# Later square and scaling in the expert blocks, and a first gather on row numbers read from DRAM

## The chip, the cores and the metric

The kernel runs on one core of one Trainium2 chip. The metric is device time in microseconds (us) of one execution, the median of three. A profiled execution has its own time; durations below come from that one. The engines are PE (TensorE), DVE (VectorE), ACT (ScalarE), POOL (GpSimd) and SP (SyncE, which here only issues DMAs). POOL issues the indirect DMAs: gathers and scatters by row numbers that lie in SBUF.

## The reference

One decoder layer on 2048 tokens of 1024 numbers, all float32: RMSNorm and an input projection, two groups of attention heads, an output projection with a residual, then a mixture of experts, and a last RMSNorm. Only the experts matter here:

```python
n2 = rms_norm(x, norm2_g)            # x: tokens after attention and residual
# router: each token picks 1 of 4 groups, then 2 of the 8 experts in it, with two gates
h  = silu(xb @ w_gate[e]) * (xb @ w_up[e])      # 1024 -> 512, xb: rows of n2 of one expert
y  = h @ w_down[e]                              # 512 -> 1024
out[token] += gate * y                          # for both experts of a token
result = rms_norm(x + out, final_g)
```

There are 32 experts; how many tokens each gets depends on the data.

## The kernel before, in words

The program is a row of stages: input projection, attention, output projection with the router, and `experts` (the one that is changed). The router's stage leaves in DRAM the normalised rows (`n_scratch`), the sums so far (`acc_scratch`) and a list of slots (`slots_scratch`), three numbers for each: the token's row, its gate, and its row once more if this is the token's last expert (otherwise a row out of range, which a DMA skips). A block is up to 128 slots of one expert. Every expert has one **full block**, and before it a **small block** of 64 slots for each 64 tokens too many. On this input there are 32 full blocks and 15 small ones; they alternate or full blocks follow each other.

PE's order in a full block: the gate product `g_ps` (24 matrix products), the up product `u_ps` in two halves (`u_done` after each), with the transposes of the first half of the hidden rows in the middle of the second half (`turn_h`), the transposes of the next block's rows (`turn_x`), then the down product `y_ps`. The down product's first half waits for the first half of `hT` (`split_hT(b, 0)`), its second half for the second (`split_hT(b, 1)`). Between them lies `turn_h(b, 1)`. Products are made of high and low parts, so every weight is split: ACT copies its high part (`highs`, 12 pieces of 128x1024 for an expert), DVE subtracts for the low part (`lows`, 12 pieces). While expert e is worked on, ACT and DVE split the weights of e+1, in an order written out by hand in `full_block` of each engine. The raw pieces come over SP's queue, and SP waits for the low parts that free their place.

A small block works with 64 rows: ACT copies the partial sums out (`hid`, `u_part`), PE folds them (`fold_parts`), ACT takes the silu (`act_g`), DVE makes the hidden rows. The next block's rows are copied by `copy_xT`. At the end ACT scales one half of the sums (`y_part`) and DVE the other (`y`), by the gates in `own`.

Two side jobs run in every block. **The sum**: POOL's `add` scatters `y` of the block before into `acc_scratch` by the rows in `own`, with addition in the DMA. **The last norm**: `fetch_whole` gathers finished rows from `acc_scratch` into `whole`; in the next block ACT squares them (`square`, with the sum in `ss`), POOL makes the root (`normal_root`, outputs `var` and `rstd`), DVE scales them (`normalize`, output `final`), POOL stores them (`store`). `move_on` waits for the scatter to land, takes the new rows to fetch, and after it `own` gets this block's slots; the scaling of the block's results waits for that. `gather_ahead` fetches the rows of the block after next. POOL's order in a full block is `add`, `normal_root`, `aim_store`, `store`, `gather_ahead`, `move_on`, `own`, `fetch_whole`; in a small block `gather_ahead` comes before `move_on` and `store` after `own`.

At the entry POOL loads the whole list of slots in three DMAs of its own queue, then two small tables of padding rows, clears three tiles, waits for all five DMAs, takes the row numbers of block 0 out of the list (`gather(0)`), and gathers. PE spins on 40 transposes, transposes the gathered rows, spins on 16 more and begins with block 0.

Lines of the profile: `add` 1774, `normal_root` 1789 and 1792, `store` 1803, `gather` 1762 and 1766, `move_on` 1812, `own` 1845 (full) and 1827, 1831 (small), `fetch_whole` 1782, `square` 1903, `copy_xT` 1908, `copy_hT` 1913, full `hid` 1945, full `y` 1955, small `y_part` 1931, `highs` 1940, `lows` 1978, `split_hT` 1989, `normalize` 1996, `turn_x` 2063.

Of the kernel before, what the change touches and what calls it, by code (L numbers as in the profile page):

```python
# [1615 lines left out]
def experts(nc, sem, n2_d, acc_d, slots_d, empty_d, final_g, power, out, w_gate, w_up, w_down, ident, passed, wg, wu, starts, order, hi_ready,  # L1616
# [5 lines left out]
    with ExitStack() as ctx:  # L1622
        def sb(name, shape, dt=F32):
            return ctx.enter_context(nc.sbuf_tensor(name, shape, dt, align_bytes=boundary(shape)))
# [23 lines left out]
        pads = sb("pads6", [P, 3])  # L1648
        ss = sb("ss6", [P, 1])
# [26 lines left out]
        x_cleared = sem("p6_x_cleared")  # L1676
        y_scaled = sem("p6_y_scaled")
# [62 lines left out]
        with nc.Block() as block:  # L1740
            @block.sync
            def _(sp):
                sp.dma_start(g_bc[:, :], row_broadcast(final_g, D)).then_inc(g_in, 16)

# [9 lines left out]
            def _(pool):  # L1754
# [3 lines left out]

                def gather(b):
# [6 lines left out]
                    pool.indirect_dma_start(x[:, :], None, n2_d,  # L1766
                                            bass.IndirectOffsetOnAxis(ap=fetch[:, :], axis=0),
                                            bounds_check=SEQ - 1, oob_is_err=False).then_inc(x_in, 16)
# [68 lines left out]
                def full_block(b, e, replaced):  # L1837
# [3 lines left out]
                    store(b)  # L1841
                    if replaced:
                        gather_ahead(b)
                    move_on(b)
# [4 lines left out]
                listed = slots_d.rearrange("(p b) c -> p (b c)", p=P)  # L1849
                slot = slots[:, :, :].rearrange("p b c -> p (b c)")  # L1850
                SMALL = slice(3 * N_EXPERTS, None)
# [12 lines left out]
                pool.memset(whole[:, :], 0.0).then_inc(at_ready, 1)  # L1864
                pool.memset(final[:, :], 0.0).then_inc(at_ready, 1)
# [109 lines left out]
            def _(dve):  # L1975
# [68 lines left out]
                for k in range(EARLY_PIECES, PIECES):  # L2044
                    low(0, k)
# [255 lines left out]
```

## Time and profile before

| | |
|---|---|
| median of three runs | 2077.36 us (2075.55, 2077.36, 2087.81) |
| the profiled execution's own time | 2084.54 us, span 2082.6 us |
| PE busy | 1935.8 us, 93% of the span |
| DVE, ACT, POOL busy | 1344.3, 1166.8, 868.4 us (65%, 56%, 42%) |
| mean granted clock of PE | 0.971 of full speed |

The experts' stage fills the span from 1195 us on. Times in the rows below are us from the span's start. In a timeline row stand start, duration, engine, line, operation, what it writes and reads, and in brackets how long the engine sat idle before it and what ended that.

### The profile page before, as it was taken

The page shows a single profiled execution, that of the slowest core. Times are in us where ns is not written, and L with a number is a line of the kernel's source. Part 1 is how long each engine was busy: PE and PEld are TensorE (multiplying, and loading weights), DVE is VectorE, ACT ScalarE, POOL GpSimd, SP SyncE. Part 2 cuts the span into 40 slices and gives each one's busy share as a digit, 9 for nine tenths or more (in the row PEclk, how much of TensorE's full clock was granted, in tenths as well). Part 3 has the DMA queues.
Part 4 walks back from the last instruction along what each step waited for, and adds up shares of the span by engine and source line. Part 5 has one row for each costly group of instructions (what it writes and reads, how often), then busy time and mean ns, then how long its engine had stood idle before and what let it go on. Part 6 is the DMA issues. An engine that isn't in the chain of part 4 may idle for free. (4 is left out here: it accounts for less than half of the span.)

```text
span 2082.6 us, 39849 instructions
## 1 busy us (share of the span) xinstructions
PE 1935.8 (93%) x12329; PEld 1646.0 (79%) x12330; DVE 1344.3 (65%) x2479; ACT 1166.8 (56%) x2436; POOL 868.4 (42%) x1044
## 2 busy tenths in 40 slices
PE   7999999979999999989999679899999999999996
PEld 6888888867777787878878568788888888788885
DVE  5333333339888888845656559766777777787764
ACT  4211111128888889853333248666666667686763
POOL 3332222213656644431332335445454345344544
PEclk9999999979999999989999889999999999999998
DMA  7433334375363543224543569968878978987852
GB/s 224 147 122 122 121 121 123 114 187 151 107 189 98 131 112 92 69 72 152 166 167 126 209 197 368 359 219 295 288 267 289 361 243 292 364 300 288 287 196 71
DMA packets 230803, 406.35 MB, mean 195 GB/s; under 512 B 31201, under 2 KB 169057, under 8 KB 206480
## 3 DMA queue, kind: packets, MB, share of 16 engines
q1 hardware_dynamic: 201328, 352.08, 49.7%
q0 software_dynamic: 29376, 53.03, 9.6%
q8 instruction: 53, 0.87, 0.2%
q14 instruction: 46, 0.38, 0.1%
HBM read 345.83 MB, written 111.15 MB: 219 GB/s over the span
## 5 line engine op out<-in xcount | busy, mean ns | idle before, releaser
L747 ACT ACTIVATE prob<-score,nmax 128x512 f32<-128x512 f32 (+3 forms) x464 | 264.4, 580 | 24.7 <-DVE nmax L897 24.1
L65 PE MATMUL proj<-w_in_lo,n1T_hi 128*128 128x512 f32 (+1 forms) x640 | 242.8, 379 | 3.5 <-DVE w_in_lo L250 3.4
L897 DVE TENSOR_REDUCE nmax<-score 128x2 f32<-128x1024 f32 (+3 forms) x232 | 212.5, 920 | 39.9 <-PE score L945 38.4
L66 PE MATMUL proj<-w_in_hi,n1T_lo 128*128 128x512 f32 (+1 forms) x640 | 237.3, 371 | 0.0
L67 PE MATMUL proj<-w_in_hi,n1T_hi 128*128 128x512 f32 (+1 forms) x640 | 237.1, 371 | 0.0
L812 POOL TENSOR_SCALAR prob<-prob,scale,lam 128x512 f32<-128x512 f32 (+3 forms) x168 | 139.1, 840 | 152.7 <-DVE scale L884 143.1
L1774 POOL DMA_INDIRECT acc_scratch<-y,own x47 | 143.9, 3062 | 96.7 <-ACT y L1955 79.7
L269 DVE TENSOR_TENSOR cosx<-proj,rope_sb 128x512 f32<-128x512 f32 (+1 forms) x64 | 37.9, 592 | 213.2 <-PE proj L67 213.2
L1978 DVE TENSOR_TENSOR wd_lo<-raw_pieces,wd_hi 128x1024 fp32r<-128x1024 f32 x128 | 148.2, 1217 | 7.5 <-ACT wd_hi L1962 7.5
L764 ACT COPY aT<-aT_ps 128x512 f32<-128x512 f32 (+3 forms) x232 | 122.6, 528 | 51.0 <-PE aT_ps L962 49.1
L1978 DVE TENSOR_TENSOR wg_lo<-raw_pieces,wg_hi 128x1024 fp32r<-128x1024 f32 x124 | 146.9, 1218 | 5.3 <-ACT wg_hi L1940 3.9
L962 PE MATMUL aT_ps<-ident,prob 128*128 128x128 f32 x792 | 130.6, 280 | 18.7 <-DVE prob L903 14.9
L65 PE MATMUL u_ps<-wu_lo,xT 128*128 128x256 f32 x512 | 147.3, 288 | 0.0
L1978 DVE TENSOR_TENSOR wu_lo<-raw_pieces,wu_hi 128x1024 fp32r<-128x1024 f32 x124 | 145.8, 1216 | 0.0
L66 PE MATMUL u_ps<-wu_hi,xT 128*128 128x256 f32 x512 | 144.8, 283 | 0.0
L67 PE MATMUL u_ps<-wu_hi,xT 128*128 128x256 f32 x512 | 144.8, 283 | 0.0
L191 ACT CAST qkT<-qkt_ps 128x512 fp32r<-128x512 f32 (+1 forms) x62 | 31.3, 508 | 196.6 <-PE qkt_ps L424 189.6
L359 POOL TENSOR_TENSOR roped<-roped,cosx 128x512 f32<-128x512 f32 (+1 forms) x56 | 61.6, 1100 | 191.3 <-DVE roped L273 191.3
L65 PEld LDWEIGHTS proj<-w_in_lo,n1T_hi 128*128 128x128 f32 x640 | 121.4, 190 | 24.0 <-issue 3.9
L980 PE MATMUL o_ps<-v_sb,aT 128*128 128x128 f32 x1088 | 136.9, 277 | 1.7 <-ACT o_swa L779 1.6
L65 PE MATMUL y_ps<-wd_lo,hT 128*128 128x512 f32 x256 | 109.6, 428 | 31.1 <-DVE hT L1989 31.1
L67 PEld LDWEIGHTS proj<-w_in_hi,n1T_hi 128*128 128x128 f32 x640 | 121.4, 190 | 21.4
(305 smaller groups left out, 5532.9 us busy)
## 6 DMA issues: line engine op xcount, KB each, us to landing
raw_pieces<-in_w_down SPq DMA_DIRECT2D x64, 1024.0 KB, 9.7
raw_pieces<-in_w_gate SPq DMA_DIRECT2D x62, 1024.0 KB, 6.4
raw_pieces<-in_w_up SPq DMA_DIRECT2D x62, 1024.0 KB, 7.6
qk_scratch<-qkT SPq DMA_DIRECT2D x94, 256.0 KB, 2.4
xT_sb<-in_xT SPq DMA_DIRECT2D x16, 512.0 KB, 5.1
h<-in_x SPq DMA_DIRECT2D x16, 512.0 KB, 6.3
acc_scratch<-h SPq DMA_DIRECT2D x16, 512.0 KB, 3.0
n_scratch<-n SPq DMA_DIRECT2D x16, 512.0 KB, 5.5
```

The lines of the kernel that those rows point to most:

```text
L65: pe.matmul(out, hi, w_lo, start=first, stop=False)
L66: pe.matmul(out, lo, w_hi, start=False, stop=False)
L67: return pe.matmul(out, hi, w_hi, start=False, stop=last)
L359: pool.tensor_tensor(roped[:, s, head:head + heads, :], roped[:, s, head:head + heads, :], cosx[:, n % 2, 0:heads, :], ALU.add).then_inc(r ...
L747: act.activation(prob[:, n % RING, c, 0:w], score[:, n % BUFS, c, 0:w], ACT.Exp, bias=nmax[:, c, n:n + 1], accum_out=part[:, c, n:n + 1]). ...
L764: act.copy(aT[:, u % TURNED, 0:w], aT_ps[:, 0:w]).then_inc(aT_ready, 1)
L812: ins = pool.tensor_scalar(slot[:, 1, :], slot[:, 1, :], scale[:, 1, u:u + 1], lam[:, 5:6], ALU.mult, ALU.mult)
L897: dve.tensor_reduce(nmax[:, :, n:n + 1], score[:, n % BUFS, :, 0:w], AX.X, ALU.max, negate=True).then_inc(max_ready, 1)
L962: mm = pe.transpose(aT_ps[:, n * P:(n + 1) * P], prob[:, u % RING, c, b * P:(b + 1) * P], ident[:, :])
L980: mm = pe.matmul(o_ps[:, i % 2 * DV:(i % 2 + 1) * DV], aT[:, u % TURNED, b * P:(b + 1) * P], v[:, h % 2, j // P + b, :], start=(u == FIRST ...
L1774: pool.indirect_dma_start(acc_d, bass.IndirectOffsetOnAxis(ap=own[:, 0:1].bitcast(I32), axis=0), y[:, :], None, bounds_check=SEQ - 1, oob_ ...
L1978: dve.tensor_tensor(piece(LO, k), raw_piece(raw, k), piece(HI, k), ALU.subtract)\
```

## The change

In the blocks: `square` moves behind `copy_xT(b + 1)` (small) or behind `copy_hT(b, 0)` (full) on ACT; in the full block `normalize` moves on DVE from before `split_hT(b, 0)` to before `split_hT(b, 1)`, and pieces 3 and 4 of `lows` come ahead of `split_hT(b, 0)`; on POOL `gather_ahead` comes before `store` in the full block. At the entry: the slots of block 0 are loaded from DRAM by two small DMAs of POOL's queue straight into a new tile `entry`; the first gather goes by its row numbers; the whole list is loaded by SP's queue, after those two have landed; the padding tables are loaded after the first gather; `x` is cleared by DVE; PE's first spin is 32 transposes and waits for the two loads.

```diff
@@ sync
+                sp.wait_ge(first_in, 32)
+                sp.dma_start(slot[:, 0:3 * N_EXPERTS], listed[:, 0:3 * N_EXPERTS]).then_inc(slots_in, 16)
+                for half in range(2):
+                    sp.dma_start(slot[half * HP:(half + 1) * HP, SMALL], listed[HP:, SMALL]).then_inc(slots_in, 16)
                 for j in range(EARLY_PIECES // 2, PAIRS):
@@ gpsimd, full_block
                     aim_store(b)
-                    store(b)
                     if replaced:
                         gather_ahead(b)
+                    store(b)
                     move_on(b)
@@ gpsimd, entry
-                pool.dma_start(slot[:, 0:3 * N_EXPERTS], listed[:, 0:3 * N_EXPERTS]).then_inc(slots_in, 16)
-                for half in range(2):
-                    pool.dma_start(slot[half * HP:(half + 1) * HP, SMALL], listed[HP:, SMALL]).then_inc(slots_in, 16)
+                first_row = within(pool.value_load(order[0:1, 0:1], min_val=0, max_val=LISTED - 1))
+                low_from = ...   # 0 or HP, from small_count(pool, 1)
+                pool.dma_start(entry[HP:, :], entries[HP:, bass.ds(first_row, 1), :]...).then_inc(first_in, 16)
+                pool.dma_start(entry[0:HP, :], entries[bass.ds(low_from, HP), bass.ds(first_row, 1), :]...).then_inc(first_in, 16)
+                pool.memset(y[:, :], 0.0).then_inc(y_ready, 1)
+                pool.tensor_tensor(fold[:, :], ident[:, 0:HP], ident[:, HP:], ALU.add).then_inc(fold_ready, 1)
+                pool.wait_ge(x_cleared, 1)
+                pool.wait_ge(first_in, 32)
+                pool.sem_inc(passed, 1)
+                send_gather(entry[:, 0:1].bitcast(I32))
                 for padding in (own, pads):
                     pool.dma_start(padding[:, :], ...).then_inc(own_free, 16)
-                pool.memset(x[:, :], 0.0).then_inc(x_cleared, 1)
-                pool.memset(y[:, :], 0.0).then_inc(y_ready, 1)
-                pool.tensor_tensor(fold[:, :], ident[:, 0:HP], ident[:, HP:], ALU.add).then_inc(fold_ready, 1)
-                pool.wait_ge(own_free, 32)
-                pool.wait_ge(slots_in, 48)
-                pool.wait_ge(x_cleared, 1)
-                gather(0)
+                pool.sem_inc(fetch_ready, 1)
                 pool.memset(whole[:, :], 0.0).then_inc(at_ready, 1)
                 pool.memset(final[:, :], 0.0).then_inc(at_ready, 1)
+                pool.wait_ge(own_free, 32)
...
                 pool.sem_inc(own_ready, OWN_STEPS)
+                pool.wait_ge(slots_in, 48)
                 pool.wait_ge(x_in, 16)
                 gather(1)
@@ scalar, small_block
                     act.copy(u_part[:, 0:HALF], u_ps[:, 0, 0:HALF]).then_inc(part_out, 1)
-                    square(b)
...
                     copy_xT(b + 1)
+                    square(b)
@@ scalar, full_block
                     act.activation(hid[:, :], g_ps[:, :], ACT.Silu).then_inc(silu_ready, 1)
-                    square(b)
                     highs(3, 4, 5)
                     copy_hT(b, 0)
+                    square(b)
                     highs(6)
@@ vector, full_block
                     hidden(b, 0)
-                    normalize(b)
+                    lows(3, 4)
                     split_hT(b, 0)
                     hidden(b, 1)
-                    lows(3, 4, 5)
+                    lows(5)
+                    normalize(b)
                     split_hT(b, 1)
@@ vector, entry
+                dve.memset(x[:, :], 0.0).then_inc(x_cleared, 1)
@@ tensor, entry
-                pe.wait_ge(fold_ready, 1)
-                spin(pe, y_ps[:, 0, 0:P], ident[:, :], 40)
+                pe.wait_ge(first_in, 32)
+                spin(pe, y_ps[:, 0, 0:P], ident[:, :], 32)
                 turn_x(0)
                 spin(pe, y_ps[:, 0, 0:P], ident[:, :], 16)
+                pe.wait_ge(fold_ready, 1)
```

## Rows read from the trace of the kernel before

**Rows 1.** Busy time by stage, the blocks: PE, PEld, DVE, ACT, POOL; clock; DMA.

```profile
1222.00:2050.00 828.00, 788.23 (x4675) 688.80 (x4675) 623.52 (x693) 570.36 (x709) 398.43 (x474) 0.99 0.81 287
```

**Rows 2.** Waits in the blocks: who for whom, us in total, times, longest.

```profile
PE y_ps L65 <- DVE hT L1989: 31.1, 46, 2.7
PE g_ps L2081 <- ACT y_part L1927: 7.6, 5, 2.6
...
PEld y_ps L65 <- DVE wu_lo L1978: 30.8, 30, 1.1
...
ACT y_part L1931 <- POOL own L1831: 53.1, 11, 6.1
ACT sq L1903 <- DMA whole<-acc_scratch,whole_at: 48.1, 29, 4.5
```

**Rows 3.** Timeline of the entry, POOL and PE.

```profile
1195.28 0.59 POOL L1852 DMA_DIRECT2D slots<-slots_scratch  x1 [6.49 <-POOLq L1138]
...
1211.06 0.19 POOL L1762 COPY fetch<-slots 128x1 int32 x1 [9.98 <-DMA pads<-in_empty]
1212.16 1.11 POOL L1766 DMA_INDIRECT x<-n_scratch,fetch  x1 [0.92 <-POOL fetch L1762]
...
1216.55 1.97 PE L2063 MATMUL xT_ps<-ident,x 128*128 128x128 f32 x8 [8.88 <-DMA x<-n_scratch,fetch]
...
1221.58 0.78 PE L65 MATMUL g_ps<-wg_lo,xT 128*128 128x512 f32 x1
```

**Rows 4.** DMA issues of the entry: KB each, median us to landing.

```profile
slots<-slots_scratch POOLq DMA_DIRECT2D x2, 720.0 KB, 10.5
...
slots<-slots_scratch POOLq DMA_DIRECT2D x1, 48.0 KB, 5.9
```

**Rows 5.** Line 1766, the 48 gathers of rows, whole run.

```profile
DMA to landing us min/median/max: 3.4/8.4/10.2
```

**Rows 6.** Timeline of three full blocks, ACT and POOL: from square to square.

```profile
1228.20 1.05 ACT L1903 ACTIVATE sq<-whole 128x1024 bf16<-128x1024 f32 x1
...
1246.93 1.05 ACT L1903 ACTIVATE sq<-whole 128x1024 bf16<-128x1024 f32 x1
...
1252.17 1.06 POOL L1803 DMA_INDIRECT out<-final,final_at  x1 [2.22 <-DVE final L1996]
...
1254.80 1.13 POOL L1766 DMA_INDIRECT x<-n_scratch,fetch  x1 [0.88 <-DMA acc_scratch<-y,own]
...
1257.31 1.02 POOL L1782 DMA_INDIRECT whole<-acc_scratch,whole_at  x1 [0.68 <-issue]
...
1267.13 1.06 ACT L1903 ACTIVATE sq<-whole 128x1024 bf16<-128x1024 f32 x1 [1.36 <-DMA whole<-acc_scratch,whole_at]
```

**Rows 7.** Timeline of the second full block, DVE and PE.

```profile
1249.94 1.28 DVE L1996 SCALAR_TENSOR_TENSOR final<-whole,rstd,gf_bc 128x1024 f32<-128x1024 f32 x1 [0.29 <-POOL rstd L1792]
...
1253.79 2.35 DVE L1978 TENSOR_TENSOR wu_lo<-raw_pieces,wu_hi 128x1024 fp32r<-128x1024 f32 x2
...
1256.61 0.49 PE L65 MATMUL y_ps<-wd_lo,hT 128*128 128x512 f32 x1 [0.47 <-DVE hT L1989]
```

**Rows 8.** Timeline of a small block, POOL and ACT.

```profile
1382.64 0.18 POOL L1789 TENSOR_TENSOR var<-ss,power 128x1 f32<-128x1 f32 x1 [3.15 <-ACT sq L1903]
...
1385.20 1.02 ACT L1908 CAST xT<-xT_ps 128x1024 fp32r<-128x1024 f32 x1 [0.50 <-PE xT_ps L2063]
...
1389.70 0.18 POOL L1831 COPY own<-pads 64x2 int32<-64x2 int32 x1 [0.17 <-POOL own L1827]
```

**Rows 9.** Timeline of the last full block, ACT.

```profile
2055.29 1.06 ACT L1903 ACTIVATE sq<-whole 128x1024 bf16<-128x1024 f32 x1 [0.53 <-DMA whole<-acc_scratch,whole_at]
...
2058.60 0.37 ACT L1913 CAST hT<-g_ps 128x256 fp32r<-128x256 f32 x1 [2.16 <-PE g_ps L2071]
```

**Rows 10.** The chain of waits, its end: start us, us, what.

```profile
2063.68 4.20 DMA x<-acc_scratch,own
```

**Rows 11.** Line 1774, the 47 scatters: duration in ns, smallest, median, largest.

```profile
L1774 POOL DMA_INDIRECT acc_scratch<-y,own x47: 1586/2332/7558, 1222.2 to 2052.2; - x47
```

More of the change, by code:

```diff
@@ L1648, in experts @@
         pads = sb("pads6", [P, 3])
+        entry = sb("entry6", [P, 3])
         ss = sb("ss6", [P, 1])
@@ L1676, in experts @@
         x_cleared = sem("p6_x_cleared")
+        first_in = sem("p6_first_in")
         y_scaled = sem("p6_y_scaled")
@@ L1743, in _ @@
                 sp.dma_start(g_bc[:, :], row_broadcast(final_g, D)).then_inc(g_in, 16)
+                listed = slots_d.rearrange("(p b) c -> p (b c)", p=P)
+                slot = slots[:, :, :].rearrange("p b c -> p (b c)")
+                SMALL = slice(3 * N_EXPERTS, None)
+                sp.wait_ge(first_in, 32)
+                sp.dma_start(slot[:, 0:3 * N_EXPERTS], listed[:, 0:3 * N_EXPERTS]).then_inc(slots_in, 16)
+                for half in range(2):
+                    sp.dma_start(slot[half * HP:(half + 1) * HP, SMALL], listed[HP:, SMALL]).then_inc(slots_in, 16)
                 for j in range(EARLY_PIECES // 2, PAIRS):
@@ L1757, in within, with send_gather @@
                                               "an expert has at most SEQ tokens, so at most SLOT_BLOCKS blocks")
+                def send_gather(at):
+                    pool.indirect_dma_start(x[:, :], None, n2_d,
+                                            bass.IndirectOffsetOnAxis(ap=at, axis=0),
+                                            bounds_check=SEQ - 1, oob_is_err=False).then_inc(x_in, 16)
                 def gather(b):
@@ L1765, in gather @@
                     pool.sem_inc(passed, 1)
-                    pool.indirect_dma_start(x[:, :], None, n2_d,
-                                            bass.IndirectOffsetOnAxis(ap=fetch[:, :], axis=0),
-                                            bounds_check=SEQ - 1, oob_is_err=False).then_inc(x_in, 16)
+                    send_gather(fetch[:, :])
                 def add(b):
@@ L1847, in full_block @@
                     fetch_whole(b)
-                listed = slots_d.rearrange("(p b) c -> p (b c)", p=P)
-                slot = slots[:, :, :].rearrange("p b c -> p (b c)")
-                SMALL = slice(3 * N_EXPERTS, None)
-                pool.dma_start(slot[:, 0:3 * N_EXPERTS], listed[:, 0:3 * N_EXPERTS]).then_inc(slots_in, 16)
-                for half in range(2):
-                    pool.dma_start(slot[half * HP:(half + 1) * HP, SMALL], listed[HP:, SMALL]).then_inc(slots_in, 16)
+                entries = slots_d.rearrange("(p b) c -> p b c", p=P)
@@ new lines, in _ @@
+                first_row = within(pool.value_load(order[0:1, 0:1], min_val=0, max_val=LISTED - 1))
+                low_from = nc.s_assert_within(((small_count(pool, 1) + (HP - 1)) >> 6) * HP, 0, HP, skip_runtime_bounds_check_because=
+                                              "a count of at most SMALL_BLOCKS gives 0 or 1")
+                pool.dma_start(entry[HP:, :], entries[HP:, bass.ds(first_row, 1), :].rearrange("p b c -> p (b c)")).then_inc(first_in, 16)
+                pool.dma_start(entry[0:HP, :], entries[bass.ds(low_from, HP), bass.ds(first_row, 1), :].rearrange("p b c -> p (b c)"))\
+                    .then_inc(first_in, 16)
```

## The prediction

> **What bounds the kernel now.** The busy time by stage comes first. In the 828 us of the blocks PE is busy for 788.23, at a clock of 0.99 [rows 1]. So 40 us are idle PE, and about 1% of 828, 8 us, is lost to low clock: 48 us is the most that the moves inside the blocks can give. Next, PE's waits say where the 40 us lie: 31.1 us in 46 waits of the down product for `hT` from DVE, 7.6 us in five waits of the late fold for `u_part` from ACT [rows 2]. Of the 46, 30 have low parts of the weights just ahead on DVE (30 waits of the weight load for `wu_lo`) [rows 2]; these stand before the second half of the down product. Last, what makes ACT and DVE late: ACT sat 48.1 us, 29 times, in front of `square` until fetched rows landed [rows 2]; behind it in ACT's order stand the copies for `hT`, and in a small block the silu and the second `u_part`. The entry is a chain of its own: POOL's first DMA starts at 1195.28, the first gather at 1212.16 after 9.98 us of idle for a padding table, queued behind the whole list; PE starts on the rows at 1216.55 and on block 0 at 1221.58 [rows 3].
>
> **The entry.** Removed from the path: the list (two parts of 720 KB that landed 10.5 us after issue) [rows 4] and the padding tables behind it. Added: two register reads (no row shows them alone; 0 to 2 us, I take 1, since all that POOL does between the end of its wait and the fetch copy is short), two small loads of 0.59 us issue each [rows 3]; their landing is unseen. From above the 48 KB part bounds it, 5.9 us beside the rest of the list [rows 4], from below the fastest gather, 3.4 us [rows 5]; I take 4, nearer the small end, as 1.5 KB moves. So `first_in` comes at 1195.3 + 1 + 0.6 + 4 = 1201, the gather is issued at 1201.5. Alone it took 1216.55 - 1212.16 = 4.4 us [rows 3]; now the list on SP's queue and the raw weights run beside it, as in the blocks, where the median is 8.4 and the worst 10.2 [rows 5]. I take 7: PE has its rows at 1208.5, **8 us earlier**. Ends: 1204.5 (12 earlier) and 1214 (2.5 earlier). Under it lie PE's 32 spins: at the 0.25 us of the cold transposes (1.97 for eight [rows 3]) they take 8 us from 1201, to 1209 at most, level with the gather. The two clears and the fold on POOL lie under the loads' landing; the clear of `x` on DVE, about as long as a POOL copy of the tile, lies in time in which DVE has nothing else. On SP the three list loads stand ahead of the raw pieces of expert 1 and wait for 1201; those pieces are used only in the second half of block 0. The second gather now waits for the list, due at 1201 + 10.5 = 1212, and for the padding that is queued behind the first gather; issued near 1215 it lands by 1224 at 8.4, and PE wants it when the up product of block 0 is done, some 12 of a block's 18.3 us (below) after the first product at 1213.5. It just fits; one or two us may be lost there.
>
> **The full blocks.** ACT's `square` moves from right after the silu to after `copy_hT(b, 0)`. In the last block, where no weights are split, that copy ends at 2058.97, and the square would have begun at 2055.29 - 0.53 = 2054.76 without its wait [rows 9]; the copy hangs on PE there, as it does in the other blocks. So the square moves 4.2 us later, and most of the 48.1 us of waiting (1.7 each) fits under that. But the rows also come later, since the fetch hangs on the square of the block before: 1246.93 square, 1257.31 fetch, 1267.13 next square, a **loop of 20.2 us** [rows 6], while an undisturbed block takes 18.73 (1228.20 to 1246.93) [rows 6], 0.47 of it a wait for `hT` [rows 7], so 18.3 at PE's own pace. Putting the gather before the store shortens the loop: POOL idled 2.22 us before the store [rows 6], and the gather with its copy, 1253.23 (end of the store) to 1255.93, is 2.7 us. So the gather fills that idle time and the loop becomes about 20.2 - 2.0 = 18.2, equal to PE's pace. That balance is what the stage's gain depends on.
>
> On DVE, what stood between the two halves of `hT` was three low parts of 1.15 each (2.35 for two) [rows 7], 3.5; now one and the scaling, 1.15 + 1.28 = 2.4 [rows 7]. With 3.5 the shown wait was 0.47 [rows 7]; 2.4 is 1.1 less, which leaves PE 0.6 to spare, so the 30 waits of the second half should go unless the scaling itself waits for the root. Ahead of the first half DVE gets 2.3 us of low parts for 1.28 of scaling plus its wait; PE's margin there is about 1 us, so this costs nothing where DVE was on time and gains where it had waited for the root. Moved low parts free their raw places no later than before, so SP's queue keeps its pace. I give the 46 waits 24 of their 31 us back.
>
> **The small blocks.** The silu and the second `u_part` no longer stand behind the square: 7 of the 7.6 us. Low clock follows several of these stalls; I take 3 of the 8 us back. What gets late is POOL: the root now waits for the square behind `copy_xT`, which ends at 1386.22; with 1.2 for the square the root starts at 1387.5 instead of 1382.64 [rows 8]. From there to `own` it was 7.2 us, of which 3.4 were waits for PE and for the scatter, so `own` comes near 1391.8 for 1389.88 [rows 8], 2 us later, and with it ACT's `y_part`, DVE's `y`, and on ACT the first `highs` of the next full block. By my count their slack there is used up, not exceeded; I charge 2 us for the 15 of them. Stage: 24 + 7 + 3 - 2 = **32 us**.
>
> **The tail.** The last full block has no `highs` to hide behind. Its square moves from 2055.29 to 2058.97 [rows 9], and with it root, scaling, store, `own` and the last gather of sums, on which the end hangs (2063.68, 4.20 us) [rows 10]: **3.7 us lost**.
>
> **Sum.** -8 - 32 + 3.7 = -36.3. The profiled execution took 2084.54, so 2048; it lies 7.2 above the median of 2077.36, and from that I forecast **2041 us**.
>
> **Rivals.** 1. The loop gives it back: if the fetch lands as much later as the square is moved (scaling late on DVE, store late, fetch late), the second half of `hT` waits for the scaling instead of for low parts. For it: the new loop of 18.2 has no slack against 18.3. Against: full blocks rarely follow each other more than three times, and a small block resets it. Then the stage gives only the fold and clock, 10: 2077 - 8 - 10 + 4 = 2063.
>
> 2. POOL is shut out by DVE. The scatters took 1.6 to 7.6 us, median 2.3 [rows 11], and the long ones lie where DVE ran low parts back to back. The changed DVE order has fewer gaps. If half of the 47 blocks get 2 us more on POOL's chain from square to fetch, the loop is over 20 us again and the stage gives nothing beyond the fold: 2077 - 8 - 7 + 4 = 2066. The Trainium skill speaks for it: "SBUF — State Buffer", section "Who interferes with whom", says that a DVE instruction with two SBUF inputs contends with a GpSimd instruction that reads SBUF, and one waits for the whole of the other. The trace agrees in part: 7.6 us at worst, yet the median scatter of 2.3 us ran beside such low parts too.
>
> 3. **Slower**: the late `own`. Place: ACT's `y_part` at the end of each small block, already idle for `own` 53.1 us in 11 waits [rows 2]. What is beyond the slack passes to the next block's `highs`, its silu, `hT`, and PE, 15 times. To be 21 us slower than before it must add 21 + 36 = 57 to the forecast, 3.8 us in each small block; at 4.5 us each it gives 2041 + 67 = 2108. For it: my count leaves no slack. Against: it needs twice the delay that I find.
>
> 4. The entry does not pay: the first gather is slowed by the list, or the second gather is late, and the 8 us are gone: 2049.
>
> **How the numbers follow.** Forecast 0.70, rival 1 0.10, rival 2 0.06, rival 3 0.05, rival 4 0.09. The low end is all of the 48 us with the entry's 12 and the tail's loss: 2077 - 56 = 2021, taken as 2022; the high end is rival 1, 2063. About 1% (21 us) is what a measurement here can tell from no change, so faster means below 2056.6: the forecast's case but for its upper end, rival 4, and a bit of rival 1: 0.79. Rivals 1 and 2 give most of 0.15 for the same, rival 3 and a rest 0.06 for slower.
>
> **What would show it.** Right: block 0's first product near 1213; waits for `hT` under 10 us and hardly any at the late fold; the wait before `square` a third of 48.1; square to fetch in a full block near 8.5 us instead of 10.4; last gather of sums some 4 us later against the last down product. Wrong: DVE's scaling waiting long for the root, with PE's waits for the second half of `hT` still there (rivals 1 and 2); or ACT's `y_part` waiting well over 53.1 + 2 x 15 = 83 us and the first half of `hT` late after each small block (rival 3).

## The result and the profile after

The changed kernel takes **2062.29 us** (2059.87 to 2064.01) where the kernel before takes 2076.45 us (2074.87 to 2087.81) beside it: a ratio of 0.9922, interval 0.9895 to 0.9950. It is faster by 14 us, 0.8%, where faster by over 1% had the chance of 0.79; 2041 was forecast, and 2062 lies at the upper edge of the range. Its profiled execution took 2059.87 us with a span of 2058.2; before it was 2084.54 and 2082.6. So from trace to trace 24.4 us of span went, where the sum said 36.3.

The stage of the blocks, as in [rows 1]:

```profile
1222.00:2030.00 808.00, 787.14 (x4712) 693.73 (x4711) 621.89 (x694) 562.33 (x709) 432.66 (x476) 0.99 0.83 294
```

20.9 us of 808 are idle PE now, where 39.8 of 828 were. The clock is 0.99 of the full 2.4 GHz as before. PE works on the same products with half of its holes; the next rows say which holes went, and which are new. Waits of the blocks, as in [rows 2]:

```profile
PE g_ps L2088 <- DVE hid L2017: 15.6, 14, 3.0
PE y_ps L65 <- DVE hT L2004: 4.5, 9, 0.8
...
ACT y_part L1946 <- POOL own L1843: 82.6, 15, 5.5
ACT y L1970 <- POOL own L1857: 37.5, 29, 2.4
...
ACT sq L1918 <- DMA whole<-acc_scratch,whole_at: 22.2, 20, 2.7
```

The wait for `hT` fell from 31.1 us to 4.5, the one at the late fold from 7.6 to nothing, ACT's wait before `square` from 48.1 to 22.2. In their place stands a wait that was not there: the transposes of the hidden rows (`turn_h`, line 2088) for DVE's `hid`, 15.6 us in 14 waits. There are 15 small blocks, and ACT's wait for `own` at their end is 82.6 us in 15. One of them, on POOL, ACT, DVE and PE, as in [rows 8]:

```profile
1341.21 1.06 ACT L1918 ACTIVATE sq<-whole 128x1024 bf16<-128x1024 f32 x1 [1.46 <-DMA whole<-acc_scratch,whole_at]
...
1342.45 0.19 POOL L1801 TENSOR_TENSOR var<-ss,power 128x1 f32<-128x1 f32 x1 [7.26 <-ACT sq L1918]
...
1347.66 0.18 POOL L1843 COPY own<-pads 64x2 int32<-64x2 int32 x1 [0.17 <-POOL own L1839]
...
1347.88 1.11 ACT L1946 ACTIVATE y_part<-y_ps,own 64x1024 f32<-64x1024 f32 x1 [5.51 <-POOL own L1843]
...
1349.02 1.29 DVE L2038 SCALAR_TENSOR_TENSOR y<-y_ps,own,y_part 64x1024 f32<-64x1024 f32 x1 [4.31 <-ACT y_part L1946]
1350.34 3.50 DVE L1993 TENSOR_TENSOR wg_lo<-raw_pieces,wg_hi 128x1024 fp32r<-128x1024 f32 x3
1353.87 0.42 DVE L2017 TENSOR_TENSOR hid<-hid,u_ps 128x256 f32<-128x256 f32 x1
...
1354.35 0.44 PE L2088 MATMUL g_ps<-ident,hid 128*128 128x128 f32 x2 [1.77 <-DVE hid L2017]
```

Read it downward. The square stood 1.46 us for its rows, and root and `own` on POOL wait for the square. `own` at 1347.84 releases ACT's `y_part`, that releases DVE's `y`, behind it DVE has three low parts to make, and only then `hid`, without a gap: 6.45 us from `own` to the end of `hid`. PE was there 1.77 us before its transposes.

The same chain stands in the other small blocks. From the square's end to `own` POOL takes 5.4 to 5.5 us in all 15, which is why ACT's 15 waits are all 5.5. The square waited for its rows in nine of them, 11.5 us in all, and in these PE's wait for `hid` is the square's wait and 0.3 us more. In five blocks the square did not wait, and PE waited 0.22 to 0.25 us; in the last not at all. So 11.5 of the 15.6 us are late rows, passed on whole.

From one square to the fetch that hangs on it, in a full block, as in [rows 6]:

```profile
1321.40 1.06 ACT L1918 ACTIVATE sq<-whole 128x1024 bf16<-128x1024 f32 x1 [0.20 <-DMA whole<-acc_scratch,whole_at]
...
1326.36 1.09 POOL L1769 DMA_INDIRECT x<-n_scratch,fetch  x1 [0.87 <-DVE final L2011]
...
1330.51 1.85 POOL L1794 DMA_INDIRECT whole<-acc_scratch,whole_at  x1
```

9.1 us where it was 10.4; the gather stands in the time in which POOL had idled before the store. Over the 31 full blocks that have a block behind them the mean is 9.1 us where it was 10.7. The rows then land 9.3 us after the fetch where they landed after 8.4, so that square to landing takes 18.4 us instead of 19.1. The entry, as in [rows 3]:

```profile
1199.86 6.07 PE L59 MATMUL y_ps<-ident 128*128 128x128 f32 x32 [10.97 <-DMA entry<-slots_scratch]
...
1218.54 0.48 PE L65 MATMUL g_ps<-wg_lo,xT 128*128 128x512 f32 x1
```

Block 0 begins 3.0 us earlier than before, not 8. The DMAs issued there say why, as in [rows 4] (KB each, median us to landing):

```profile
raw_pieces<-in_w_down SPq DMA_DIRECT2D x2, 1024.0 KB, 13.0
slots<-slots_scratch SPq DMA_DIRECT2D x2, 720.0 KB, 7.5
...
entry<-slots_scratch POOLq DMA_DIRECT2D x2, 0.8 KB, 2.4
x<-n_scratch,entry POOLq DMA_INDIRECT x1, 12.9
```

The two small loads landed after 2.4 us (4 were assumed), but the gather behind them took 12.9 (7 were assumed, and 10.2 at worst). At the other end, as in [rows 9]:

```profile
2031.28 1.06 ACT L1918 ACTIVATE sq<-whole 128x1024 bf16<-128x1024 f32 x1
...
2044.24 1.23 DVE L2069 TENSOR_TENSOR x<-x,y 128x1024 f32<-128x1024 f32 x1 [7.54 <-DMA x<-acc_scratch,own]
```

The last square stands behind `copy_hT` and the last addition waits 7.54 us for its rows; it was 3.52 before: 4.0 us lost at the tail.

### The profile page after: what moved, and what is told of

It is laid out like the page before. It is cut to its first block and busy times, and to the rows that moved or that the text cites. A ratio compares the mean times of both kernels' runs of the same rounds, so it can differ in the third digit from the quotient of the medians.

```text
span 2058.2 us, 39811 instructions
## 1 busy us (share of the span) xinstructions
PE 1929.2 (94%) x12321; PEld 1645.5 (80%) x12322; DVE 1342.1 (65%) x2480; ACT 1159.6 (56%) x2436; POOL 895.4 (44%) x1041
## 5 line engine op out<-in xcount | busy, mean ns | idle before, releaser
L897 DVE TENSOR_REDUCE nmax<-score 128x2 f32<-128x1024 f32 (+3 forms) x232 | 212.4, 919 | 39.8 <-PE score L945 38.4
L269 DVE TENSOR_TENSOR cosx<-proj,rope_sb 128x512 f32<-128x512 f32 (+1 forms) x64 | 37.9, 592 | 213.6 <-PE proj L67 213.6
L1993 DVE TENSOR_TENSOR wg_lo<-raw_pieces,wg_hi 128x1024 fp32r<-128x1024 f32 x124 | 146.3, 1220 | 11.8 <-ACT wg_hi L1955 11.2
L962 PE MATMUL aT_ps<-ident,prob 128*128 128x128 f32 x792 | 130.6, 280 | 18.3 <-DVE prob L903 14.4
L66 PEld LDWEIGHTS proj<-w_in_hi,n1T_lo 128*128 128x128 f32 x640 | 121.6, 190 | 18.6
L980 PEld LDWEIGHTS o_ps<-v_sb,aT 128*128 128x128 f32 x1088 | 128.2, 192 | 4.0 <-ACT o_swa L779 3.7
```

The lines of the kernel that those rows point to most:

```text
L66: pe.matmul(out, lo, w_hi, start=False, stop=False)
L269: dve.tensor_tensor(cosx[:, slot, 0:heads, :], src, cos.to_broadcast([P, heads, HD]), ALU.mult)
L897: dve.tensor_reduce(nmax[:, :, n:n + 1], score[:, n % BUFS, :, 0:w], AX.X, ALU.max, negate=True).then_inc(max_ready, 1)
L962: mm = pe.transpose(aT_ps[:, n * P:(n + 1) * P], prob[:, u % RING, c, b * P:(b + 1) * P], ident[:, :])
L980: mm = pe.matmul(o_ps[:, i % 2 * DV:(i % 2 + 1) * DV], aT[:, u % TURNED, b * P:(b + 1) * P], v[:, h % 2, j // P + b, :], start=(u == FIRST ...
L1993: dve.tensor_tensor(piece(LO, k), raw_piece(raw, k), piece(HI, k), ALU.subtract)\
```

## Experiments

Two readings of the missing 12 us (36.3 less 24.4) stood against each other. **Two mis-sized terms**: the first gather and the late `own` of the small blocks each cost what the rows show, and each can be had back. **The loop**: PE is held to the pace of square, root, gather, store, `own`, fetch, landing, square, and what is saved in one place is waited for in another. Each run was compared with the kernel before on the same chip, so ratios are what is set side by side; the changed kernel itself, run twice more, had 0.9895 and 0.9877.

**Which half of the change pays.** One kernel has the new entry and the old blocks, one the new blocks and the old entry.

```diff
# e1_entry: in the blocks square, normalize, lows and gather_ahead in their old places
# e2_blocks: at the entry the list on POOL's queue, gather(0) from it
```

> The entry of the change alone, the blocks in the order of before. Theory (the entry is worth little, since the first gather lands 12.9 us after its issue beside 1.5 MB of list and 2 MB of raw weights): block 0 begins near 1218.5 instead of 1221.6, the waits in the blocks stay at 31 us for hT and 8 us at the late fold, the time is 3 us below before (0.998 to 0.999). Rival (the entry carries most of the 14 to 16 us that the change gained): 0.993 to 0.994.

> The moves in the blocks alone, with the entry of before. Theory: waits for hT fall from 31 to about 5 us, the late fold's to 0, and some 15 us of new waits of PE stand in front of the transposes of hid in full blocks that follow a small one; the tail's last gather of sums costs 4 us; 10 to 13 us below before (0.994 to 0.995). Rival (entry): no more than 3 us below before (0.998 to 1.000).

Measured: e1 2088.70 us, ratio 0.9993 (0.9971 to 1.0016); e2 2064.99 us, ratio 0.9885 (0.9856 to 0.9915). The blocks carry the whole gain; of the entry the interval leaves 6 us at most, so 3 may be in it and 8 are not. The waits of e1 and then of e2:

```profile
PE y_ps L65 <- DVE hT L2004: 40.9, 48, 2.7
PE g_ps L2097 <- ACT y_part L1942: 5.4, 3, 2.5
...
ACT sq L1918 <- DMA whole<-acc_scratch,whole_at: 58.6, 34, 4.5
```

```profile
PE g_ps L2072 <- DVE hid L2002: 16.4, 15, 2.9
PE y_ps L65 <- DVE hT L1989: 4.1, 9, 0.5
...
ACT y_part L1931 <- POOL own L1831: 82.7, 15, 5.5
```

With the old order the waits for `hT`, for the late fold and at the square stay, whatever the entry does (the sum of the first is even larger than before); the new wait for `hid` and ACT's longer one for `own` come with the block moves alone.

**What delays the first gather.** In e3 the raw pieces of expert 1 wait on SP until the gather has landed; in e9 the list waits too; in e12 the raw pieces wait for the list as well.

```diff
# e3_raw_wait
+                sp.wait_ge(x_in, 16)
                 for j in range(EARLY_PIECES // 2, PAIRS):   # raw pieces
# e9_both_wait: e3, and ahead of the list
-                sp.wait_ge(first_in, 32)
+                sp.wait_ge(x_in, 16)
# e12_list_then_raw: as e9, but ahead of the raw pieces
+                sp.wait_ge(slots_in, 48)
```

> The changed kernel, with one more wait on SP: the raw pieces of expert 1 are loaded only when the rows of block 0 have landed (the list still goes beside the gather). Theory (the raw pieces' 2 MB slow the gather): it lands 6 to 9 us after its issue instead of 12.9, block 0 begins 4 to 7 us earlier, and the time is as much below the changed kernel, 0.989 to 0.991 of before. Rival (the list alone is enough, or the late issue comes from POOL's 1.99 us of descriptors under DVE's low parts): landing over 11 us, block 0 near 1218, the changed kernel's 0.992.

> The changed kernel with both the list and the raw pieces of expert 1 loaded only when the rows of block 0 have landed. Theory (the list beside it is what slows the first gather): it lands 4.5 to 5.5 us after its issue instead of 12.9, block 0 begins 7 to 8 us earlier, and the time is 5 to 8 us below the changed kernel, if the later list doesn't hold up the second gather. Rival (the gather is slow by itself after the entry loads, or the second gather gives it back): landing over 8 us, or PE's first wait for rows of block 1 takes over 4 us; within 3 us of the changed kernel.

> The changed kernel, with the list loaded when the rows of block 0 have landed, and the raw pieces of expert 1 when the list has. Theory (in the run in which both went at once after the first gather, the second gather came late because list and raw pieces shared the engines): block 0 begins 9 us earlier counted from PE's first spin, the list lands in 4 to 5 us instead of 7.9, PE's wait for the rows of block 1 falls from 6.1 us to under 2, and the time is 5 to 9 us below the changed kernel. Rival (the second gather waits for POOL's own work between the two, or the raw pieces now come too late for block 0): PE waits 3 us or more for rows or weights in blocks 0 and 1, and the time is within 4 us of the changed kernel.

Measured: e3 2061.41 us (ratio 0.9870, 0.9841 to 0.9899), e9 2065.01 (0.9902, 0.9877 to 0.9928), e12 2064.26 (0.9871, 0.9844 to 0.9898); in the group of e12 the changed kernel itself took 2065.05. The gather landed after 10.7 us in e3, where 6 to 9 were expected, and after 5.2 in e9. PE and POOL in e9:

```profile
1200.90 5.92 PE L59 MATMUL y_ps<-ident 128*128 128x128 f32 x32 [11.14 <-DMA entry<-slots_scratch]
1207.00 1.09 PE L2081 MATMUL xT_ps<-ident,x 128*128 128x128 f32 x8 [0.18 <-DMA x<-n_scratch,entry]
...
1218.22 0.18 POOL L1777 COPY fetch<-slots 128x1 int32 x1 [7.30 <-DMA slots<-slots_scratch]
...
1228.29 1.97 PE L2081 MATMUL xT_ps<-ident,x 128*128 128x128 f32 x8 [6.08 <-DMA x<-n_scratch,fetch]
```

The cause is shown: with nothing beside it the gather hides under the spins, and block 0's first product follows the first spin by 9.6 us instead of 18.7. It does not pay: 6.08 of these 9 us are waited for in block 0 itself, since the second gather needs the list, and the list now starts later: POOL waits 7.30 us for it. In e12, with the raw pieces held back too, the parts of 720 KB still landed after 7.7 us (4 to 5 were expected) and PE waited 5.7 us for the rows of block 1 (under 2 were expected), so the raw pieces are not what makes the second gather late. The remaining 3 us are not to be seen in the medians.

**How much the late `own` of the small blocks can give back.** Four other orders of the small block or of the store, and one other scatter:

```diff
# e4_own_first: small block on POOL
-    add, normal_root, aim_store, gather_ahead, move_on, own, store, fetch_whole
+    add, aim_store, move_on, own, normal_root, gather_ahead, store, fetch_whole
# e7_own_mid
+    add, normal_root, aim_store, move_on, own, gather_ahead, store, fetch_whole
# e5_small_old: small block on ACT, square back in its old place
                     act.copy(u_part[:, 0:HALF], u_ps[:, 0, 0:HALF]).then_inc(part_out, 1)
+                    square(b)
...
                     copy_xT(b + 1)
-                    square(b)
# e6_pool_old: full block on POOL, the store ahead of the gather again
+                    store(b)
                     if replaced:
                         gather_ahead(b)
-                    store(b)
# e8_plain_scatter: add(b) without compute_op=ALU.add (leaves out the sum over a token's two experts)
```

> The changed kernel, with POOL's order in a small block made: scatter, aim_store, move_on and own, and only then the root, gather_ahead, store and fetch, so that own no longer waits for the late square. Theory (own is late because POOL's order puts it behind the root and the gather): ACT's wait for own in y_part falls from 82.6 us to 50 or less, the 15.6 us of PE's waits for hid fall under 4, the late fold stays free of waits, and the time is 8 to 12 us below the changed kernel, 0.986 to 0.989 of before. Rival (own is late because the scatter lands late): y_part still waits over 75 us, PE's waits for hid stay over 12 us, 0.991 to 0.993.

> The changed kernel, in small blocks with the gather_ahead behind own instead of ahead of move_on (the root stays early). Theory (own waits for POOL's gather, 2.7 us): y_part's wait falls from 82.6 us to 50 or less, PE's waits for hid under 6 us, 6 to 12 us below the changed kernel. Rival (own waits for the scatter, which lands just then): y_part's wait falls by less than 20 us, and POOL's own wait for the scatter takes the place of the gather; the fetch comes later by what of the gather no longer fits under that wait; between 4 us below and 8 us above the changed kernel.

> The changed kernel with the square of the small blocks back in its old place, ahead of the silu. Theory (the late square makes own late, own makes hid late): ACT's wait for own in y_part falls to about 55 us, PE's waits for hid fall under 5 us, the late fold and the silu wait again (5 to 8 us of PE); the time is 3 to 8 us below the changed kernel. Rival (own is late because the scatter lands 13 us after its issue, wherever the square stands): y_part still waits 70 us or more, PE's waits for hid stay over 12 us and the fold's come on top: 5 to 9 us above the changed kernel.

> The changed kernel with POOL's store ahead of gather_ahead again in full blocks. Theory (the loop from square to square is near PE's pace, and the gather before the store is what keeps it there): from square to the next fetch of whole it takes 10 us or more instead of near 8.5, the waits before the square rise from 22 us to over 50, DVE's scaling waits longer for the root, PE's waits for hT rise from 4 to over 20 us; 15 to 30 us above the changed kernel. Rival (the later square alone hides the fetch, the order on POOL is free): within 4 us of the changed kernel.

> The changed kernel with the scatter of y writing its rows instead of adding them, which leaves the sum over a token's two experts out of the computation. Theory (PE's waits for hid come from own, and own from the scatter, which lands 13 us after its issue): if the plain scatter lands sooner by 3 us or more, ACT's wait for own in y_part falls from 82.6 us by as much for each of the 15 small blocks as POOL's gather in front of own allows (2 us or less), PE's waits for hid fall from 17.5 to 8 us or less, and the time is 5 to 12 us below the changed kernel. Rival (own comes when POOL's root and gather are through, and the scatter has landed long before): own and hid as in the changed kernel, time within 3 us of it. If the plain scatter lands no sooner, the run tells nothing of either.

> The changed kernel once more, as the measure for three variants of it on the same chip. Both theories: 2060 to 2066 us, executions within 4 us of each other; PE waits near 16 us for hid and near 4 us for hT.

Measured, with the changed kernel at 2061.58 (ratio 0.9895, 0.9862 to 0.9928) beside e5, e6 and e7:

| kernel | us | ratio to before | against the changed kernel |
|---|---|---|---|
| e4_own_first | 2122.09 | 1.0155 (1.0122 to 1.0189) | +57 (against e2 beside it) |
| e7_own_mid | 2101.47 | 1.0085 (1.0054 to 1.0115) | +40 |
| e5_small_old | 2097.68 | 1.0065 (1.0043 to 1.0086) | +36 |
| e6_pool_old | 2084.33 | 1.0000 (0.9976 to 1.0024) | +23 |
| e8_plain_scatter | 2061.03 | 0.9891 (0.9860 to 0.9922) | none, by the ratio |

e4 and e7 bring `own` earlier (ACT waits 59.9 and 67.6 us for it instead of 82.6), and both lose. In e4:

```profile
PE y_ps L65 <- DVE hT L2004: 43.8, 19, 6.0
PE g_ps L2088 <- DVE hid L2017: 18.2, 11, 3.8
...
ACT sq L1918 <- DMA whole<-acc_scratch,whole_at: 75.8, 25, 7.3
...
POOL whole_at L1824 <- DMA acc_scratch<-y,own: 119.3, 15, 9.1
```

POOL waits 8 us in each small block for the scatter to land, with root, gather, store and fetch queued behind that wait; DVE's scaling and with it `hT` come late, and `hid` is no better. In e7 the same wait is 33.3 us in 14, `hid` falls to 7.0 us in 5, and `hT` rises to 40.5 in 18. In the small blocks of e4 and e7 the fetch is issued 11.5 and 10.6 us after the square (9.0 in the changed kernel) and its rows land 6.9 and 6.7 us after that (3.4): the chain from square to square has itself become longer. In e5 `own` comes early (ACT waits 23.9 us in 5 for it), and the rows come late:

```profile
PE g_ps L2098 <- ACT y_part L1942: 40.8, 13, 5.1
...
ACT sq L1918 <- DMA whole<-acc_scratch,whole_at: 74.2, 22, 7.1
...
ACT y_part L1946 <- POOL own L1843: 23.9, 5, 6.3
```

The square now waits in front of the silu and the second `u_part`, and the late fold costs 40.8 us, more than the 7.6 of before: a full block squares later now, so its fetch is issued later, and a square in the old place of a small block meets rows that are still on their way. So the small block's move is needed by the full block's move. In e6 the loss has the size that was expected and another place:

```profile
PE g_ps L2088 <- DVE hid L2017: 29.4, 29, 2.2
PE y_ps L65 <- DVE hT L2004: 6.1, 12, 0.6
...
ACT y L1970 <- POOL own L1857: 81.2, 31, 3.6
```

The square's wait stays at 27.3 us and `hT` at 6.1; what is late is `own` of the full blocks behind the store, ACT stands at `y` for it (81.2 us where it was 37.9), and `hid` is late 29 times instead of 14. e8 shows what sets `own` in the changed order: the scatter without addition landed after 9.7 us instead of 11.5 (medians), and ACT's wait stayed at 82.5 us in 15. It is POOL's own order behind the late square, not the scatter. PE's wait for `hid` was 12.9 us there, with 18.8 us of waits before the square.

**The tail.** In e10 the last block alone squares and scales in the old places; e11 is e9 and e10 together.

```diff
                     act.activation(hid[:, :], g_ps[:, :], ACT.Silu).then_inc(silu_ready, 1)
+                    if not replaced:      # the last block
+                        square(b)
...
                     copy_hT(b, 0)
-                    square(b)
+                    if replaced:
+                        square(b)
...                                           # normalize(b) on DVE in the same way
```

> The changed kernel with square and scaling of the last block alone in their old places. Theory (the late square of the last block delays the last gather of sums, on which the end hangs): DVE's wait for that gather falls from 7.5 us to about 3.5, and the time is 3 to 4 us below the changed kernel. Rival (the end hangs on something else): no difference beyond 1 us.

> e9_both_wait and e10_tail together. Theory: their gains add up, 8 to 12 us below the changed kernel, 2050 to 2054 us. Rival: what the entry gains is lost to the first blocks, 2058 us or more.

Measured: e10 2063.65 us (ratio 0.9901, 0.9870 to 0.9932), e11 2060.94 (0.9896, 0.9866 to 0.9927). The last addition waits 5.3 us for its rows in e10 instead of 7.5; 2 us in a median that moves by 3 between groups cannot be told, and nothing adds up in e11.

**Is the wait for `hid` the loss, or does the loop hold PE anyway?** After the runs above the tally of two mis-sized terms was in doubt: each way to an earlier `own` cost more than it gave, but each also moved the fetch or the square. e13 leaves POOL's order alone and takes ACT out of the chain: in a small block ACT copies its half unscaled without waiting for `own`, DVE adds the halves, waits for `own`, and scales. e14 is e13 with the edits of e12 and e10.

```diff
-                    act.wait_ge(own_ready, (b + 2) * OWN_STEPS)
-                    act.activation(y_part[HP:P, :], y_ps[0:HP, ...], ACT.Copy, scale=own[0:HP, 1:2])
+                    act.copy(y_part[HP:P, :], y_ps[0:HP, ...])
...
-                    dve.scalar_tensor_tensor(out=y[HP:P, :], in0=y_ps[HP:P, ...], scalar=own[HP:P, 1:2], in1=y_part[HP:P, :], ...)
+                    dve.tensor_tensor(y_part[HP:P, :], y_ps[HP:P, ...], y_part[HP:P, :], ALU.add)
+                    dve.wait_ge(own_ready, (b + 2) * OWN_STEPS)
+                    dve.tensor_scalar(y[HP:P, :], y_part[HP:P, :], own[HP:P, 1:2], None, ALU.mult)
```

> The changed kernel, in small blocks with ACT's copy of the partial sums no longer scaled, so that it waits for no own; DVE adds the other half, waits for own in its place, and scales. Theory (PE's waits for hid come from ACT being held in front of the next block's highs until own is there): ACT's 82.6 us of waiting for own in small blocks are gone, PE's waits for hid fall from about 16 us to under 5 us, and the time is 6 to 12 us below the changed kernel. Rival (DVE, which then waits for own itself and only after it does the next block's low parts, holds hid as before; or the scatter's time does): PE's waits for hid stay over 10 us, the time is within 4 us of the changed kernel.

> e13_act_free and e12_list_then_raw together, and square and scaling of the last block in their old places. Theory: the gains add up, 12 to 22 us below the changed kernel, 2040 to 2050 us. Rival: the chain from square to square takes up what PE gains, 2055 us or more.

> The changed kernel again, as the measure for three variants of it on the same chip: 2058 to 2066 us, PE's waits for hid near 16 us.

Measured: e13 2081.25 us (ratio 0.9957, 0.9937 to 0.9977), e14 2081.44 (0.9952, 0.9933 to 0.9972), the changed kernel beside them 2065.05 (0.9877, 0.9850 to 0.9905). The waits of e13:

```profile
PE y_ps L65 <- DVE hT L2003: 29.9, 19, 3.2
PE g_ps L2089 <- DVE hid L2016: 3.1, 3, 1.3
...
ACT sq L1919 <- DMA whole<-acc_scratch,whole_at: 62.5, 30, 4.5
...
DVE y L2041 <- POOL own L1844: 24.3, 15, 1.9
```

and a small block with the full block behind it:

```profile
1341.89 1.06 ACT L1919 ACTIVATE sq<-whole 128x1024 bf16<-128x1024 f32 x1 [0.29 <-DMA whole<-acc_scratch,whole_at]
...
1349.34 3.50 DVE L1992 TENSOR_TENSOR wg_lo<-raw_pieces,wg_hi 128x1024 fp32r<-128x1024 f32 x3
...
1349.56 1.91 POOL L1816 DMA_INDIRECT out<-final,final_at  x1 [1.04 <-issue]
1351.77 1.96 POOL L1795 DMA_INDIRECT whole<-acc_scratch,whole_at  x1 [0.30 <-issue]
...
1358.17 1.06 ACT L1919 ACTIVATE sq<-whole 128x1024 bf16<-128x1024 f32 x1 [3.11 <-DMA whole<-acc_scratch,whole_at]
```

The same two steps of POOL in the changed kernel, in the small block shown above:

```profile
1348.88 1.02 POOL L1815 DMA_INDIRECT out<-final,final_at  x1 [1.04 <-issue]
1350.21 1.03 POOL L1794 DMA_INDIRECT whole<-acc_scratch,whole_at  x1 [0.30 <-issue]
```

Two things follow. The wait for `hid` falls from 18.2 us to 3.1, though `own` comes no earlier and DVE waits 24.3 us for it: the chain from `own` to `hid` has become 1.7 us shorter, since `y_part` is gone from it and `y` takes 0.75 us instead of 1.29. And the kernel is 16 us slower, because the rows of the next square come later. In the changed kernel a small block's fetch is issued 9.0 us after its square, the rows land 3.4 us after that, and ACT comes to the next square after 14.2 us; none of these squares waits more than 0.1 us. In e13 the fetch is issued after 9.8 us and the rows land 5.9 us after that (means of 15), 15.7 us in all, and ACT, which comes 1.3 us earlier, waits in 14 of 15 blocks. Even at its old time it would have waited. Behind that square stand the root, DVE's scaling and the second half of `hT`; the wait for `hT`, 5.3 us in the changed kernel beside it, is 29.9. What changed on POOL is in the rows: with the shorter chain DVE's low parts begin 0.8 us after `own` instead of 2.5, and store and fetch, which began ahead of them and now begin among them, take 1.9 and 2.0 us instead of 1.0 each, in 14 of the 15 blocks. Why the rows take 1.5 us more to land after the longer issue is not settled.

## Why the prediction was wrong

From trace to trace, where the forecast had −36.3 and the span shows −24.4:

| step | forecast | measured |
|---|---|---|
| entry | −8 | −3.0 |
| waits for `hT` | −24 | −26.6 |
| late fold | −7 | −7.6 |
| late `own` of the small blocks | +2 | +15.6 (wait for `hid`) |
| tail | +3.7 | +4.0 |
| clock, and what no wait holds | −3 | −6.8 (the rest) |

Of the rest 5.8 us are PE's own: from the first product of the blocks to the last it was busy for 805.2 us before and 799.4 after, with 4776 records of its operations in either trace. The granted clock stood at half (1.2 GHz) for 13.6 us of that time before and for 10.2 after, which makes 1.7 us by estimate; the other 4 are open.

**Entry: the failed step is "I take 7".** The gather was priced by the gathers in the blocks [rows 5], which run beside steady weight loads. At the entry 1.5 MB of list and 2 MB of raw pieces are issued in the same moments as the gather, and it took 12.9, more than the worst of 10.2. e3 and e9 show that this is the cause, and the list the larger part of it: 2.2 us go with the raw pieces, another 5.5 with the list. The last sentence of that paragraph, that the second gather "just fits", fails as soon as the first is fast: it gave back 6 us in e9. Rival 4 named both, at a chance of 0.09; e1 bears it out.

**Full blocks: the waits were right, the loop was not.** `hT` was forecast under 10 and is 4.5, and the fold is gone; the square's wait was forecast at a third of 48.1 and is 22.2. The failed step is "the loop becomes about 20.2 - 2.0 = 18.2". The 20.2 was one block's; over the 31 full blocks with a block behind them, square to landing became 0.7 us shorter (19.1 to 18.4), not 2.0: the fetch is issued 1.6 us sooner after the square, but the rows land 0.9 us later after the fetch, 0.6 of it because POOL takes longer to issue it (1.8 us for 1.2). ACT comes to the next square after 18.3 us where it need not wait for it, so there is no slack, and the landing varies by block (3.0 to 11.8 us): 19 of the 31 next squares wait, nine of them in small blocks.

**Small blocks: the failed steps are the 2 us and "their slack there is used up, not exceeded".** The prediction's terms, 1387.5 + 7.2 - 3.4, give `own` at 1391.3, not 1391.8. Counted from the end of the transposes of the next block's rows, `own` came after 6.0 us before and after 8.4 in the changed kernel (means of 15), 2.4 later. From the root's start to `own` POOL takes 5.4 us, where 3.8 had been left once 3.4 us of waits were taken off: 0.9 of that idle time stands before nearly every gather of the trace and stays, and the copy of the row numbers takes 0.9 us, beside DVE's scaling, instead of 0.18. The count of the slack had stopped at ACT's first `highs`; behind `y_part` stand DVE's `y` and three low parts, all ahead of `hid`. That alone holds PE for 0.2 to 0.3 us in a block. The larger part is a term that was put at nothing: the square's own wait for its rows. In a small block it now stands ahead of the root and `own`, and its 11.5 us reach PE whole. So this is rival 3's place at a quarter of the price that it needed, fed by the late rows of rival 1.

That ACT's wait for `own` came out at 82.6 us, where the prediction had set 83 as its mark, is luck. ACT now squares just before that wait, so each wait is POOL's 5.5 us from square to `own`, however late the square was; and the 53.1 us of before leave out four blocks in which ACT waited for PE there instead.

**The loop: half right.** Rival 1's time, 2063, is what was measured, and so are its late rows, but not its place: `hT` did not wait again. The late rows reach PE through the square of the small blocks, `own` and `hid`, and the small blocks are what was to reset the loop. e4, e7 and e13 bring `own` or PE ahead, and in each the chain from a small block's square to its rows becomes longer; the wait moves to the next square and to `hT`. So none of the orders tried gives the 15.6 us back. An order that brings `own` earlier and leaves the fetch where it is was not run.

**POOL shut out by DVE: another place than was named, and it is there.** The scatters, as in [rows 11]:

```profile
L1786 POOL DMA_INDIRECT acc_scratch<-y,own x47: 1582/2302/2654, 1222.1 to 2027.9; - x47
```

The longest is 2.65 us where it was 7.56, and the median did not move (2.30 for 2.33). POOL's other steps became longer. The copy of `own` in the full blocks, before and after (ns, smallest, median, largest):

```profile
L1845 POOL COPY own<-slots x32: 186/189/1267, 1237.7 to 2061.1; 128x3 int32 x31, 128x3 int32<-128x3 int32 x1
L1857 POOL COPY own<-slots x32: 189/888/899, 1236.6 to 2037.1; 128x3 int32 x31, 128x3 int32<-128x3 int32 x1
```

In the trace after, 30 of the 32 took 0.88 to 0.90 us, and each of the 30 ran beside a low part of DVE; no copy that took 0.2 us did. The median fetch took POOL 1.84 us instead of 1.03, and with shorter scatters POOL is still busier in the blocks, 432.7 us for 398.4. The rows show that these steps take longer beside DVE's low parts; that they wait for them is the rule of the Trainium skill ("SBUF — State Buffer", section "Who interferes with whom"), from which the prediction drew a loss, and with 0.89 us beside a low part and 0.19 without the trace agrees with it. The price was not the 2 us in half of the blocks that rival 2 set: the square to the fetch became 1.6 us shorter, which is only 0.4 less than the forecast 2.0.

**The last line of the sum**: 7.2 us were taken off because the profiled execution lay that far above the median of three. That median was low: beside the experiments the kernel before had medians of 2083.16 to 2091.53, the changed kernel 2061.58 to 2065.05, so the gain there is 21.6 and 26.5 us. The miss of 21 us against 2041 is these 7.2, the 11.6 by which the profiled execution missed 2048.3, and the 2.4 by which that lies below its median. Why the old order's executions scatter more (2069.55 to 2101.39, against 2058.16 to 2068.65) was not settled; the profile of e1, with a span of 2095.5, has longer waits at the square and at `hT` than [rows 2].

No kernel tried is clearly faster than the changed one.

## What to carry to other kernels

When a step is moved later, follow what waits for its last product through every engine's queue to the bound engine, and count the gaps in that chain: the delay passes as soon as the gaps are used up, and so does every wait that the moved step itself still has. A sum of waits is not a delay, since it depends on when the waiting engine arrives; count the delay from a fixed event on the bound engine. Where a loop across engines and DMAs is as long as the bound engine's own pace, measure the loop again in each variant, for a move on one engine can make the steps of another longer, as DVE's low parts did POOL's. A transfer's time is to be read from a row with the same traffic issued at the same moment, and a gain at the start of a pipeline counts only as far as the second transfer keeps up.

## What was not expected of the hardware

- The gather of 128 rows landed after 4.4 us when the other loads had been issued long before [rows 3], after 5.2 with list and raw pieces held back (e9), 10.7 beside the list, and 12.9 beside the list and two raw pieces of 1 MB; two loads of 0.8 KB took 2.4.
- The scatter with addition landed after 11.5 us in the median, the one without after 9.7.
- A copy of 128x3 numbers on POOL took 0.19 us alone and 0.89 beside a low part of DVE; the issue of a gather of 128 rows took 1.0 us in the changed kernel's small blocks and 2.0 in those of e13, where it begins among low parts.
